# Retention head: three groups of state matmuls moved into the next gate columns, and norm weights loaded before the first frame tile

## What was changed

The groups `new_states(0)` and `new_states(1)` are issued from inside the following gate part: group 0 after three of the eight feature tiles of `gate(1)`, group 1 after one feature tile of `gate(2)`. Group 2 stays behind `gate(2)`, group 3 where it was. The waits inside the groups, their banks and the program of every other engine in the heads are the same. At the start, ScalarE's queue issues `gains` before the first frame tile.

```diff
         def start_act(act):
+            act.dma_start(gains[:, :], a["gains"]).then_inc(sem("gains_in"), 16)
             for k in range(ON_ACT):
                 load_frames(act, k)
-            act.dma_start(gains[:, :], a["gains"]).then_inc(sem("gains_in"), 16)
...
-                def gate(n):
+                def gate(n, at_k=None, inside=None):
 
                     q, part = 4 + n // 2, n % 2
                     if part == 0:
...
                     for k in range(KD):
+                        if k == at_k:
+                            inside()
                         mm = product(pe, self.G_BANKS[n][:, 0:T], lambda W, k: W[:, slot(q), (2 * k + part) * P:(2 * k + part + 1) * P],
...
-                for n in range(3):
-                    gate(n)
-                    new_states(n)
+                gate(0)
+                gate(1, 3, lambda: new_states(0))
+                gate(2, 1, lambda: new_states(1))
+                new_states(2)
                 pe.wait_ge(sem("r_on"), TT * h + TT)
                 turn(0)
                 turn(1)
```

## What the kernel has to compute

```python
def rmsnorm(x, g):
    xf = x.astype(jnp.float32)
    y = xf * lax.rsqrt(jnp.mean(xf * xf, axis=-1, keepdims=True) + EPS)
    return (y * g.astype(jnp.float32)).astype(x.dtype)

def ret_chunk(state, qkv):            # q, k, v of one chunk; 4 heads, 256 key and 512 value columns
    ...
    qk = jnp.einsum('bihd,bjhd->bhij', q, k) * decay
    o = jnp.einsum('bhij,bjhe->bihe', qk, v)
    o = o + jnp.einsum('bihd,bhde->bihe', q * xi[None, :, :, None], state)
    new_state = (jnp.exp(lg * L)[None, :, None, None] * state
                 + jnp.einsum('bjhd,bjhe->bhde', k * zeta[None, :, :, None], v))
    return new_state, o

def ret_output(o, g, ret_gn, w_out, dtype):
    y = rmsnorm(o, ret_gn.reshape(RET_HEADS, RET_DV)).reshape(b, s, RET_HEADS * RET_DV)
    return ((jax.nn.silu(g.astype(jnp.float32)) * y) @ w_out).astype(dtype)
```

## Where the time went without the edit

| | |
|---|---|
| time, median of 3 runs | 1614.07 us (1613.97 to 1615.7) |
| profiled execution | 1614.1 us, its span 1611.9 us |
| TensorE (PE) busy | 1601.0 us, 99% of the span, granted clock 0.999 |
| chain that ended last | PE 95%, SP queue 2%, ACT 1%, DMA 1%, DVE 1% |
| DVE, ACT, POOL busy | 51%, 37%, 16% |
| all idle time of PE put down to a wait | about 5.5 us: L1722 2.8, L396 1.3, L265 1.0, others 0.4 |
| step from one gate matmul's start to the next | 0.17 us |
| retention | 4 heads, about 83 us each, from about 960 to 1320 us of the span |

### Its profile

One profiled execution on the slowest core, in us unless ns is written; L12 is line 12 of the kernel. 1 busy time (PEld: TensorE's weight loads), 2 busy tenths in 40 slices (PEclk: granted clock), 3 DMA queues, 4 the chain that ended last, 5 costly groups with the idle time before them and its releaser, 6 DMA issues.

```text
span 1611.9 us, 24112 instructions
## 1 busy us (share of the span) xinstructions
PE 1601.0 (99%) x9170; PEld 1535.7 (95%) x9170; DVE 822.2 (51%) x968; ACT 597.8 (37%) x770; POOL 262.7 (16%) x250
## 2 busy tenths in 40 slices
PE   9999999999999999999999999999999999999998
PEld 9999999989999999999999999798989899999987
DVE  6544344864454444445444344675747486444422
ACT  6333322574343332234333323424243354333322
POOL 0111122631121110221111032202020202111000
PEclk9999999999999999999999999999999999999999
DMA  7444344554244443454444345566574755444332
GB/s 219 123 120 128 110 128 128 177 185 163 63 121 130 130 130 97 127 141 131 130 130 122 108 126 191 189 227 224 199 252 167 260 182 144 130 130 130 113 125 102
DMA packets 323440, 239.07 MB, mean 148 GB/s; under 512 B 9216, under 2 KB 287936, under 8 KB 323264
## 3 DMA queue, kind: packets, MB, share of 16 engines
q1 hardware_dynamic: 322960, 237.92, 48.3%
q10 hardware_dynamic: 432, 0.50, 0.1%
HBM read 215.34 MB, written 20.94 MB: 147 GB/s over the span
## 4 chain that ended last, share of the span: by engine, by line
PE 95%; SPq 2%; ACT 1%; DMA 1%; DVE 1%; issue 0%; ACTq 0%
PE bank L167 26%; PE bank L168 26%; PE bank L169 26%; PE bank L488 2%; PE bank L489 2%; PE bank L487 2%; SPq L1568 2%; PE bank L1067 1%; PE bank L396 1%; PE bank L1653 1%; PE bank L1655 1%; PE bank L1654 1%; PE bank L1763 1%; PE bank L1035 1%; PE bank L1722 1%; PE bank L1039 1%
## 5 line engine op out<-in xcount | busy, mean ns | idle before, releaser
L144 DVE TENSOR_TENSOR WL<-RAW,WH 128x2048 fp32r<-128x2048 f32 (+3 forms) x191 | 402.7, 2110 | 289.6 <-ACT WH L137 288.8
L137 ACT ACTIVATE WH<-RAW 128x2048 fp32r<-128x2048 f32 (+3 forms) x191 | 330.0, 1730 | 565.3 <-PE bank L169 478.1
L167 PE MATMUL bank<-XH,WH 128*128 128x384 f32 x1376 | 461.1, 335 | 0.0
L169 PE MATMUL bank<-XH,WL 128*128 128x384 f32 x1376 | 459.8, 334 | 0.0
L168 PE MATMUL bank<-XL,WH 128*128 128x384 f32 x1376 | 459.7, 334 | 0.0
L167 PEld LDWEIGHTS bank<-XH,WH 128*128 128x128 f32 x1376 | 258.3, 188 | 3.4 <-issue 2.0
L168 PEld LDWEIGHTS bank<-XL,WH 128*128 128x128 f32 x1376 | 258.3, 188 | 0.2
L169 PEld LDWEIGHTS bank<-XH,WL 128*128 128x128 f32 x1376 | 258.3, 188 | 0.0
L653 POOL TENSOR_TENSOR si<-si,rsb 128x384 f32<-128x384 f32 x88 | 94.7, 1076 | 625.5 <-ACT si L524 591.1
L167 PE MATMUL bank<-AH,WH 128*128 128x384 f32 x528 | 176.4, 334 | 0.0
L168 PE MATMUL bank<-AL,WH 128*128 128x384 f32 x528 | 176.4, 334 | 0.0
(11 more groups left out here) (282 smaller groups left out, 1938.0 us busy)
## 6 DMA issues: line engine op xcount, KB each, us to landing
RAW<-w_ffn_gate_dram SPq DMA_DIRECT2D x86, 512.0 KB, 3.9
RAW<-w_ffn_up_dram SPq DMA_DIRECT2D x86, 512.0 KB, 5.1
RAW<-w_ret_in_dram SPq DMA_DIRECT2D x48, 512.0 KB, 4.6
RAW<-w_ffn_down_dram SPq DMA_DIRECT2D x48, 384.0 KB, 4.0
st<-state_ret_dram SPq DMA_DIRECT2D x32, 512.0 KB, 6.9
new_state_sample_dram<-st SPq DMA_DIRECT2D x32, 512.0 KB, 6.5
RAW<-w_ffn_down_dram SPq DMA_DIRECT2D x48, 320.0 KB, 3.4
RAW<-w_ffn_down_dram SPq DMA_DIRECT2D x22, 512.0 KB, 3.9
```

The source lines that it names most:

```text
L137: ins = act.activation(dst(WH), src, ACT.Copy)
L144: ins = dve.tensor_tensor(dst(WL), src, dst(WH).bitcast(F32), ALU.subtract)
L167: pe.matmul(ps, wh, xh, start=first, stop=False)
L169: return pe.matmul(ps, wl, xh, start=False, stop=last)
```

## Measured

New time over old: 0.9981, so close to no change.

| | kernel before | changed kernel |
|---|---|---|
| time, median of 14 runs each | 1614.78 us (1613.97 to 1617.54) | 1612.38 us (1610.62 to 1614.09) |
| ratio | | 0.9981, 95% interval 0.9973 to 0.9990 |
| profiled execution, its span | 1614.1 us, 1611.9 us | 1613.29 us, 1611.1 us |
| PE in the chain that ended last | 95% | 98% |

The time lies in the forecast range, and the ratio times 1614.07 is 1611.0 us. But the two profiled executions differ by 0.8 us only, so three things are to be told apart: the heads, the order of the loads, and the start. (The diff moves two groups, the first and the second; the title's third group stays behind its gate part.)

What follows compares the result with a forecast made beforehand. The prediction took TensorE to bound the kernel, busy 99% of the span. From 1614.07 us it took 2.8 for the heads and 0.3 for the start, giving 1611.0 us, range 1609.7 to 1612.8.

Steps and rivals of the forecast that it cites:

- The main cause: Retention heads: TensorE waits before the first group of state matmuls, once per head, 2.8 us in all four; nine gate matmuls remove it.
- no new wait: Second group of state matmuls in each head: VectorE's four updates, 3.5 us, finish within 3.9 us of TensorE work.
- The slack: Between first and second group in a head: 3.9 us of TensorE matmuls against VectorE's 3.5 us, 0.4 us to spare.
- The way to a slower time: VectorE updates behind another task of about 2.3 us; second group waits 1.9 us per head, about 1618.9 us; slower given 0.05.
- The term of the heads: Four retention heads: the wait before the first group vanishes and no matmul is added or removed, about 2.8 us won.
- The term of the first loads: Kernel start: norm weights come earlier, frame tile moves behind them; the first product's 1.3 us wait shrinks, 0.3 us won.
- the sum: Whole kernel: 1614.07 less 2.8 for the heads and 0.3 for the start, 1611.0 us.

## Afterwards

### Why the forecast time was met, and which of its terms were wrong

**The main cause was named rightly.** TensorE stood idle once per retention head in front of the first group of state matmuls, for the first scaled output tile. With nine gate matmuls ahead of the group the idle time went from 2.8 us in all to none, and the part of each head around it became shorter by 1.14, 0.88, 0.63 and 0.66 us, 3.3 us in all. Three kernels with twelve instead of eight matmuls of ones at the start show the same by their times: with the first group put back and everything else changed the kernel took 1615.19 us, as the kernel before (1615.24); with both groups moved it took 1611.02 us. So the move of the first group is what the gain needs, and the move of the second gives nothing by itself. The second group has 0.48 us to spare with three gate matmuls in front of it, which are worth 0.52 us; so, as an estimate from these two numbers, leaving it in its old place would cost hardly more than 0.04 us per head.

**The second group meets no new wait, as forecast.** The slack was forecast as 0.4 us, from VectorE's 3.5 us for a group against 3.9 us of matmuls between the two groups. In the trace the updates of head 0 end at 1048.76 and the second group starts at 1049.24: 0.48 us. The way to a slower time, a group held up by one of VectorE's longer tasks, did not occur.

**The term of the heads was too small.** 2.8 us was the sum of the listed idle times of one execution. The distances between the starts of matmuls give 3.3 us for the same pair of traces, since the step into the group also had about 0.1 us per head that the list does not count. And the wait is not a constant: it ends a chain that begins with 16 small transfers per head, then runs through ScalarE in order (copy, squares, root, scaling). In the kernel before, these transfers let ScalarE go 6.2 us after head 3's products with the old states, and the wait was 0.54 us. In the three profiles with twelve matmuls of ones and the first group in its old place it was 6.9 to 7.2 us, and the wait 1.2 to 1.55 us. That head 0 has the longest wait, from which the forecast took that nine matmuls suffice everywhere, therefore held in one trace only. The nine matmuls take up most of such a delay too: with both groups moved and an equally late landing, 7.45 us, TensorE waited 0.24 us.

With twelve matmuls of ones the gain was 3.5 us between the two profiles and 4.2 us between the medians (1615.24 and 1611.02), and the runs of the changed kernel lay within 0.4 us of each other, those of the kernel before within 1.3 us. The late head 3 is in this gain, and all four profiles with twelve have it, none of the four with eight; so for the kernels as they are 3.3 us is the better figure. Why the transfers are later there is open.

**The term of the first loads was wrong: 0.3 us forecast, none measured.** No row stood behind the 0.3 us. The first scaled tile needs both the norm weights and the frame tile. With the loads exchanged, and nothing else (twelve matmuls of ones in both kernels), it came at 5.39 us instead of 5.38, now released by the frame tile, and the kernel took 1615.35 against 1615.24 us. Two transfers on one queue were exchanged, and the second of them still landed within 0.1 us of the same moment.

**What the sum left out: the rate of the first products.** In some executions TensorE begins its products at half the rate, 0.32 instead of 0.17 us from one matmul of 384 columns to the next, for about 4.5 us, and the work behind starts 2.1 to 2.2 us later. The granted clock of the profile reads 1.00 in both cases, from 6 to 10 us; the matmuls themselves show the lower of the two levels, 1.2 GHz, since 384 columns in 0.32 us are 1.2 a nanosecond. Just before, TensorE had run its eight matmuls of ones, at half rate to their end in these executions, and then stood idle for 1.0 to 1.2 us. By the Trainium skill's "TensorE: Matmul & The Clock Gate", Part 1, the array runs at 1.2 GHz when idle and at 2.4 GHz when busy, and the moment of the change does not go by the start of the kernel, so it varies; the 0.32 us of the trace agree with its rule of one column per cycle at the lower level.

With four more matmuls of ones, which lengthen the run and fill most of the idle time, all 7 runs of the changed kernel were quick, 1610.8 to 1611.2 us; without, 8 of its first 14 took 1612.4 to 1614.1. That raised its median to 1612.38 us, above the 1611.0 forecast. The kernel before has two groups of times as well, but there 8 of 14 lie in the lower one, so the two medians differ by 2.4 us only. Like group against like group, in other runs on one chip (with the groups moved, in either order of loads, against the kernel before), the gain was 3.3 and 3.5 us; the ratio of 0.9981 stands for 3.1.

So the time lies in the forecast range partly by luck: one term was too small, one was wrong, and one was missing. The heads gave 3.3 us where 2.8 was forecast, the loads none where 0.3 was, and the half-rate start, which by the times more than half of the runs had, left the median 1.4 us above the sum.

**Open:** the half-rate start was traced only in the changed kernel, in two executions. That the upper group of the kernel before (1615.5 to 1618.2), and of the changed kernel with the old order of loads, is mostly of that kind is inferred from the times and from the runs with twelve matmuls of ones; of these, three single ones at 1617.2 to 1617.6 us stay unexplained.

### What to carry to other kernels

When an engine that sets the time waits once per loop for another, look for independent work of its own that can go in front: three eighths of an accumulation were enough here, and the remaining matmuls continue in their own bank behind the group. Size the work ahead not by the wait of one trace but by the latest landing of what the chain begins with (the wait of head 3 was 0.54 us in one trace and 1.55 in another), and check that the next consumer still finds its buffers free (here 0.48 us to spare).

Exchanging two loads that are both needed by the same instruction gains nothing when the later of the two lands at the same moment in either order. And before a gain of 0.2% is judged, see whether both profiled executions ran their first matmuls at the same rate.

### What the runs showed of the hardware

Eight matmuls of ones, which end at 4.5 to 4.8 us, did not reliably bring the products at 5.9 us to the full rate: among four profiled executions with eight of them two ran at half rate until about 10.5 us, two at full rate. With twelve, all four profiled executions ran at full rate from the first product, and that product began no later (5.83 to 5.98 us with twelve, 5.82 to 5.98 with eight). The idle time between was not what told the two kinds apart: it was 1.30 and 1.50 us where the products began at full rate, 1.04 and 1.18 where they began at half. There the matmuls of ones ended at 4.79 and 4.78 us, in the other two executions at 4.62 and 4.48: the rate had risen before their end. The rows are the matmuls of ones of the changed kernel, where the products began at half rate, and of the kernel before, where they began at full rate (shortest, median and longest in ns); a shortest one of 421 says that none ran at the higher rate:

```profile
L265 PE MATMUL bank<-ones x16: 421/421/579, 1.0 to 4.4; 128*128 128x128 f32 x16
...
L265 PE MATMUL bank<-ones x16: 274/421/581, 1.0 to 4.3; 128*128 128x128 f32 x16
```

The same holds in all eight profiles: the products began at full rate where the shortest matmul of ones took 274 or 275 ns (six) and at half rate where it took 421 (two). What makes the rate rise sooner or later is not shown here.

Groups of matmuls with 32 rows in the middle of an accumulation of another bank cost the same as between two: 0.27 us from the gate matmul in front to the group's start, in both kernels wherever there was no wait.
